# Two 256-column products of a column unit become one 512-column product, summed by VectorE at eviction

**Profiler page.** The page is one execution under the profiler, slowest core; times in us unless marked ns, Lnnn a source line. Parts: engine busy times, 40 slices in busy tenths (PEclk is TensorE's granted clock), DMA queues, the critical chain, the costliest instruction groups (busy, mean ns, idle before and its releaser), DMA issues.

```text
span 2529.9 us, 39852 instructions
## 1 busy us (share of the span) xinstructions
PE 2439.9 (96%) x15954; PEld 2232.7 (88%) x15954; DVE 1929.7 (76%) x2371; ACT 999.6 (40%) x1012; POOL 427.1 (17%) x199
## 2 busy tenths in 40 slices
PE   7999999899999999999999899999999999999998
PEld 5878787789987999799879889987999899988996
DVE  6769888889987999799877676677999466655665
ACT  2133344343333334333444444455433333333343
POOL 0000000014420443024200000000344024410430
PEclk9999999999999999999989999999999999999999
DMA  9989866947788777887858744455677555555553
GB/s 386 412 321 348 311 238 222 325 174 273 273 303 307 277 273 286 323 291 274 302 190 300 241 149 144 149 212 204 250 273 258 194 188 183 182 184 197 181 183 136
DMA packets 114474, 627.17 MB, mean 248 GB/s; under 512 B 12768, under 2 KB 12960, under 8 KB 63152
## 3 DMA queue, kind: packets, MB, share of 16 engines
q1 hardware_dynamic: 113648, 621.22, 67.3%
q10 hardware_dynamic: 704, 4.23, 0.4%
HBM read 623.27 MB, written 2.13 MB: 247 GB/s over the span
## 4 chain that ended last, share of the span: by engine, by line
PE 79%; DVE 10%; DMA 8%; ACT 2%; issue 1%; SPq 0%; DVEq 0%; POOL 0%; ACTq 0%
PE bank L1702 15%; PE bank L1703 15%; PE bank L1704 15%; PE bank L1727 8%; PE bank L1728 8%; PE bank L1729 8%; DMA piece<-ada_pieces 7%; PE bank L1508 4%; DVE lo L920 3%; DVE piece L931 3%; ACT hi L502 1%; PE bank L1614 1%; PE bank L1487 1%; PE bank L1520 1%; DMA extra<-blocks_in 0%
## 5 line engine op out<-in xcount | busy, mean ns | idle before, releaser
L502 ACT ACTIVATE hi<-raw 128x2048 fp32r<-128x2048 f32 x378 | 723.6, 1915 | 1183.8 <-PE bank L1704 734.3
L1702 PE MATMUL bank<-act,hi 128*128 128x256 f32 x3616 | 1032.9, 286 | 12.1 <-DVE lo L920 10.0
L1703 PE MATMUL bank<-act,hi 128*128 128x256 f32 x3616 | 1026.8, 284 | 0.0
L1704 PE MATMUL bank<-act,lo 128*128 128x256 f32 x3616 | 1026.6, 284 | 0.0
L920 DVE TENSOR_TENSOR lo<-raw,hi 128x2048 fp32r<-128x2048 f32 x378 | 864.8, 2288 | 203.5 <-ACT hi L502 202.7
L1702 PEld LDWEIGHTS bank<-act,hi 128*128 128x128 f32 x3616 | 697.8, 193 | 17.8 <-DVE lo L920 12.8
L1703 PEld LDWEIGHTS bank<-act,hi 128*128 128x128 f32 x3616 | 697.7, 193 | 0.3
L1704 PEld LDWEIGHTS bank<-act,lo 128*128 128x128 f32 x3616 | 697.5, 193 | 0.0
L931 DVE SCALAR_TENSOR_TENSOR piece<-piece,cond 128x1024 f32<-128x1024 f32 x290 | 413.8, 1430 | 79.7 <-DMA piece<-ada_pieces 79.5
L901 POOL TENSOR_TENSOR region<-region 128x256 f32<-128x256 f32 x88 | 205.4, 2334 | 1012.4 <-ACT region L805 1012.4
L1727 PE MATMUL bank<-hi,mid 128*128 128x512 f32 x704 | 277.0, 393 | 9.3 <-DVE lo L920 9.3
(11 more groups left out here) (176 smaller groups left out, 1707.6 us busy)
## 6 DMA issues: line engine op xcount, KB each, us to landing
raw<-w_units SPq DMA_DIRECT2D x378, 1024.0 KB, 4.8
piece<-ada_pieces SPq DMA_DIRECT2D x290, 512.0 KB, 4.8
region<-ada_pieces SPq DMA_DIRECT2D x64, 512.0 KB, 11.3
raw<-head_units SPq DMA_DIRECT2D x16, 1024.0 KB, 11.5
y<-ada_pieces SPq DMA_DIRECT2D x30, 512.0 KB, 5.6
region<-gamma_scratch ACTq DMA_DIRECT2D x4, 1024.0 KB, 6.6
x<-x_in SPq DMA_DIRECT2D x1, 2048.0 KB, 9.3
x_out<-x SPq DMA_DIRECT2D x3, 512.0 KB, 2.8
```

Of the source, the lines that this page charges most:

```text
L502: sc.activation(hi[:, slot, :], raw[:, raw_slot, :], ACT.Copy).then_inc(s_hi, 1)
L1702: pe.matmul(dst, w_hi, act[:, kt, 0:T], start=at == 0, stop=False)
L1703: pe.matmul(dst, w_hi, act[:, kt, T:2 * T], start=False, stop=False)
L1704: i_ = pe.matmul(dst, w_lo, act[:, kt, 0:T], start=False, stop=at == DK - 1)
```

**Old kernel.**

| | before |
|---|---|
| span of the profiled execution | 2529.9 us (its own time 2531.67 us) |
| TensorE busy | 2439.9 us (96%) |
| VectorE busy | 1929.7 us (76%) |
| ScalarE busy | 999.6 us (40%) |
| chain that ended last, by engine | TensorE 79%, VectorE 10%, DMA 8% |
| column products L1702, L1703, L1704 | 3616 each, 15% of the chain each |
| split of `lo` L920 | 378, mean 2288 ns |
| modulation piece L931 in the `piece` buffers | 290, 1201 to 1766 ns, median 1226 ns |
| convolution steps L1441, L1444, L1448 | 176 each, mean 541, 483 and 482 ns |
| copy at eviction in "columns" L1431 | 48, mean 421 ns in the larger group |

**Task.**

```python
def conv_ffn(h, w_in, conv_w, conv_b, w_out):
    u = h @ w_in                                   # 256 x 2048 @ 2048 x 11264
    u = lax.conv_general_dilated(u, conv_w, window_strides=(1,), padding=((CONV_W - 1, 0),), ...)
    u = u + conv_b                                 # CONV_W = 3 taps along the tokens, one filter per channel
    a, g = jnp.split(u, 2, axis=-1)
    return (a * jax.nn.gelu(g, approximate=True)) @ w_out

for layer in range(2):
    mod = (silu(c) @ ada_w[layer] + ada_b[layer])  # six sections of 2048
    h = rms_norm(x, ...) * (1.0 + sc_m) + sh_m
    y = mixer(h, in_w, ...)                        # h @ in_w, heads, y @ out_w
    x = x + g_m * rms_norm(y, ...)
    h = rms_norm(x, ...) * (1.0 + sc_f) + sh_f
    x = x + g_f * rms_norm(conv_ffn(h, ...), ...)
```

**Modification.** In "columns" and "ff_up" units, the two products that share the high weight become one product with 512 columns, into both halves of the bank; the third product still goes into the first half. VectorE adds the halves: by a `tensor_reduce` over a strided view in place of the copy in "columns", and by an extra `tensor_reduce` into an SBUF buffer `ff_sum` in "ff_up", from which the three convolution steps then read. "gates" units stay as they were.

```diff
-OWN = {("ff_up", None): 8, ...
+OWN = {("ff_up", None): 12, ...
...
+        ff_sum = extra[:, 0:T]
...
                         tile_ps = bank[2 * (tile_no % 2)][:, 0:T]
+                        tile_parts = bank[2 * (tile_no % 2)][:, :].rearrange("p (b t) -> p t b", b=2)
...
                         elif ph.kind == "columns":
-                            ve.tensor_copy(region[:, bass.ds((ph.dest + ph.units * i + j) * T, T)], tile_ps)\
-                              .then_inc(s_evac, 1)
+                            ve.tensor_reduce(region[:, bass.ds((ph.dest + ph.units * i + j) * T, T)], tile_parts, AX_X,
+                                             ALU.add).then_inc(s_evac, 1)
                         elif ph.kind == "ff_up":
...
-                            ve.tensor_scalar(out_, tile_ps, vec[:, bass.ds(ch + 2, 1)], vec[:, bass.ds(ch + 3, 1)],
+                            ve.wait_ge(s_evac, 2 + ph.t0 + i * ph.tiles + tile)
+                            ve.tensor_reduce(ff_sum, tile_parts, AX_X, ALU.add).then_inc(s_v, own.tick())
+                            mine()
+                            ve.tensor_scalar(out_, ff_sum, vec[:, bass.ds(ch + 2, 1)], vec[:, bass.ds(ch + 3, 1)],
                                              ALU.mult, ALU.add).then_inc(s_v, own.tick())
                             mine()
-                            ve.scalar_tensor_tensor(out=out_[:, 1:T], in0=tile_ps[:, 0:T - 1],
+                            ve.scalar_tensor_tensor(out=out_[:, 1:T], in0=ff_sum[:, 0:T - 1],
...
-                            ve.scalar_tensor_tensor(out=out_[:, 2:T], in0=tile_ps[:, 0:T - 2],
+                            ve.scalar_tensor_tensor(out=out_[:, 2:T], in0=ff_sum[:, 0:T - 2],
...
-                    dst = bank[2 * ((ph.t0 + j) % 2)][:, 0:T]
+                    both = bank[2 * ((ph.t0 + j) % 2)][:, :]
+                    dst = both[:, 0:T]
...
-                        pe.matmul(dst, w_hi, act[:, kt, 0:T], start=at == 0, stop=False)
-                        pe.matmul(dst, w_hi, act[:, kt, T:2 * T], start=False, stop=False)
+                        if ph.kind == "gates":
+                            pe.matmul(dst, w_hi, act[:, kt, 0:T], start=at == 0, stop=False)
+                            pe.matmul(dst, w_hi, act[:, kt, T:2 * T], start=False, stop=False)
+                        else:
+                            pe.matmul(both, w_hi, act[:, kt, :], start=at == 0, stop=False)
                         i_ = pe.matmul(dst, w_lo, act[:, kt, 0:T], start=False, stop=at == DK - 1)
```

More of the change, by code:

```diff
@@ L175 @@
 REGION = V_AT + TB * D
-OWN = {("ff_up", None): 8, ("columns", "fox"): 6, ("values", "fox"): 12, ("columns", "mlstm"): 14,
+OWN = {("ff_up", None): 12, ("columns", "fox"): 6, ("values", "fox"): 12, ("columns", "mlstm"): 14,
        ("values", "gla"): 8, ("columns", "gla"): 8}
```

**After the run.** Run time went up by 1.9%.

The changed kernel takes 2578.59 us (median of 4 runs, 2575.58 to 2579.42) against 2530.12 us for the kernel before on the same chip: the ratio is 1.0188 with a 95% interval of 1.017 to 1.0206, or about 48 us more.

A forecast was written before the change was run, and what follows sets the result against it. VectorE was to become the limit in "ff_up" units with a modulation piece: +36 us there, 11 us saved in those without, "columns" about cancelling, put at about +22 us. Forecast 2552 us, range 2522 to 2584.

The forecast's parts named there:

- VectorE becomes the limit in the units with a piece: "ff_up" units with a modulation piece: 6.0 us written out, 6.2 looped, against 5.76; half of 120 each, +36 us.
- The 56 units without a piece: "ff_up" units without a modulation piece: ample VectorE time, each saves 0.2 us, 11 us in all.
- the step of three products: TensorE in the column stages: 0.36 us before, 0.346 us after, saving about 13 ns a step, 0.2 us a unit.
- The "columns" units cancel: Reduce costs 0.27 us more than the copy where pieces set the pace; units without pieces gain 0.2 us each.
- The sum: Whole kernel: the losses and gains of the changed units together make about +22 us.
- The way to the other side: "ff_up" pieces leave GpSimd's way, 1.22 us not 1.76; VectorE fits, time falls to about 2490 us; faster 0.19.
- The price of the reduce: VectorE's reduce over 512 elements was put at 0.69 us, as a row showed.

**Why the direction was right and the size too small.**

The prediction said 2552 us, and slower; the kernel took 2578.59 us, just inside the stated range, with more than double the loss that was forecast (48 against 22 us).

**The main cause: VectorE has too little time in a unit for one more pass over the bank.** It falls on the 120 "ff_up" units in which VectorE also computes a piece of the modulation product: they take 43.6 of the 47 us between the two profiled runs. The new eviction, put with the old products, took 2582.96 us against 2533.72 us for the kernel before beside it; the merged product with the old eviction, which leaves the second half of the bank out, took 2504.61 us. The two effects do not add up (+49 and -29 against a measured +48): once VectorE paces the unit, what TensorE saves is worth about 2 us (spans of 2579.2 and 2577.0 us without and with the merge), which is within the noise. Per unit, worked out from the starts of the splits of `lo`, the busy time of VectorE between them, and the starts of TensorE's products (a pause is the time by which a distance between starts exceeds the usual 0.12 or 0.24 us):

```
ff_up stage               unit before   after   VectorE busy before   after   TensorE pauses before   after
layer 0, first group          5.75 us    6.17               5.39 us    5.74                    0 us    0.56
layer 0, second group         5.75       6.10               5.40       5.74                    0       0.49
layer 0, third group          5.76       6.05               5.39       5.78                    0       0.41
layer 1, first group          5.75       6.26               5.39       5.79                    0       0.65
layer 1, second (no piece)    5.76       5.80               3.75       4.53                    0       0.19
layer 1, third (no piece)     5.76       5.77               3.76       4.52                    0       0.14
```

In the units with a piece VectorE is not busy all the time after the change either, but the 0.3 to 0.5 us that are left are gaps before its own dependent instructions: apart from the first two units of a group, every wait of VectorE that the trace names there is for its own step before, where in the kernel before it also waited for ScalarE's half of the split. TensorE, which never paused in these units before, now pauses by 0.41 to 0.65 us per unit.

Point by point:

- *VectorE becomes the limit in the units with a piece, at 6.0 us written out and 6.2 us looped: +36 us.* Right, and 7.6 us too small: those 120 units took 43.6 us more. The last group of layer 0, mostly written out, stood at 6.05 us per unit and the first group of layer 1, mostly looped, at 6.26. Not half but 76 of the 120 units run in loops, where VectorE stands idle for 0.19 us or more between the reduce and the dependent step, as against 0.04 us where the code is written out; with the prediction's own prices this split makes 39 us.
- *The 56 units without a piece have ample VectorE time and save 0.2 us each: -11 us.* This step failed, and it is the largest error of the sum, 13 us: they took 2.1 us more. Two errors were in it. First, the step of three products was taken as 0.227 + 0.119 = 0.346 us: with the merge alone it was 353 ns in all of these units, so that TensorE saves 0.11 us per unit there (5.65 us), or 5.8 us in all. Second, ample time is not a short path. VectorE is idle for some 1.3 us in such a unit, but the split that TensorE needs next stands behind the eviction in VectorE's order, and the eviction became longer by a reduce and its wait. TensorE then paused for the split, by 0.14 to 0.19 us per unit, where it had not paused before; with the old eviction it did not pause either. These pauses took the 5.8 us and 2.1 us more. With the sum kept in a bank, where no convolution step was held up, these units took 318.8 us against 323.9: so a collision with GpSimd on that path is part of the pause.
- *The "columns" units cancel.* Right: by the starts of the splits, the four "columns" stages grew by 0.2 us in all.
- *The sum.* Its terms, +36 and -11, make +25 us, and the prediction put +22 without a term for the difference. Measured in their place were +43.6 and +2.1 us; 4.2 us more in layer 0's "ff_down" stages were not foreseen, and all else took 2.8 us less, which makes the 47 us between the two profiled runs. The "ff_down" stages grew by 7.8 us with the merge alone as well, so that the longer eviction need not be their cause. In them VectorE waited for the transfers of the pieces for 38.1 us before, 44.8 us after and 53.9 us with the merge alone; why these came later stays open.
- *The way to the other side: the piece moves out of GpSimd's way and falls from 1.76 to 1.22 us, and VectorE fits.* Half of it happened: the mean of the pieces fell from 1430 to 1326 ns.

```profile
L931 DVE SCALAR_TENSOR_TENSOR piece<-piece,cond 128x1024 f32<-128x1024 f32 x290 | 413.8, 1430 | 79.7 <-DMA piece<-ada_pieces 79.5
```

But most of the delay did not vanish, it moved (0.54 us per unit with a piece before, 0.42 to 0.47 after): the second and third convolution steps, which had never taken more than 487 ns, took up to 1059, and the split of `lo`, never over 2295 ns before, up to 2836. The Trainium skill, "SBUF — State Buffer", section "Who interferes with whom", says that a VectorE instruction with two SBUF inputs contends with a GpSimd instruction that reads SBUF, and that whichever starts first blocks the other. The trace agrees: the second and third steps read one SBUF operand before and two after, and with their first operand back in a bank they took 483 and 482 ns again, while the reduce, which reads no SBUF, stayed between 678 and 694 ns. The first step, which reads one SBUF tensor after the change, was held up in single cases too, to 980 ns, which this rule on two inputs does not cover. GpSimd gained in turn: the median of its low-part product fell from 2422 to 878 ns. The rows (count, then the shortest, median and longest in ns), for the last step and the split after, and for GpSimd's product before and after:

```profile
L1455 DVE SCALAR_TENSOR_TENSOR region<-extra,vec,region x176: 482/483/1059, 537.4 to 2502.1; 128x254 f32<-128x254 f32 x176
L922 DVE TENSOR_TENSOR lo<-raw,hi x378: 2268/2287/2836, 146.4 to 2556.9; 128x2048 fp32r<-128x2048 f32 x189
L904 POOL TENSOR_TENSOR mid<-region,mid x88: 737/2422/2670, 552.0 to 2458.7; 128x256 f32 x62, 128x256 fp32r<-128x256 f32 x26
L906 POOL TENSOR_TENSOR mid<-region,mid x88: 733/878/2617, 548.5 to 2506.2; 128x256 f32 x62, 128x256 fp32r<-128x256 f32 x26
```

- *The price of the reduce, 0.69 us.* Right to 1%. Replaced by a copy of half the width (418 ns), which leaves the second half of the bank out, with the same instructions and waits, it gave 28 us back in the units with a piece, and the kernel took 2545.59 us. So the width makes 28 of the 63 us that these units lose against the merge alone, and the extra pass as such, even as a copy, the other 35.

**What to carry to other kernels.**

Merging two products that share a weight saved little here, 7 to 13 ns in a step of 360: two products of 256 columns took 240 ns from start to start, and the one with 512 columns that replaced them 230 to 241. What the merge moves to another engine must be set against that engine's idle time in the stage itself: 0.36 us of slack in a unit does not hold a reduce of 0.69 us, though the engine was idle for a quarter of the whole span. And where an engine has time to spare, ask what stands behind the longer piece of work in its order: a split that the next unit waits for makes latency count as much as load.

**What the runs showed of the hardware that was not expected.**

A 512-column product followed by a 256-column one took 230 to 241 ns from start to start, while a row of 512-column products ran at 226 to 227; the 256-column one after it took 112 to 120. A step of both took 347 ns in some stretches and 353 in others, in loops and in written-out code alike. With the merge alone each rate held for many units on end, and it changed in the middle of a loop, at a pause of TensorE; what decides it was not tried.

Reading an operand from SBUF in place of a bank shortened a short `tensor_scalar` from 543 to 414 ns (medians), and a `scalar_tensor_tensor` of the same size not at all (483 and 484 ns); it put both in GpSimd's way, with single instructions of 0.98 to 1.06 us.
